# 1/rms of the post norms applied at the copy out of PSUM, with statistics for each token tile

### What does this kernel compute?

```python
def rms_norm(x, g):
    xf = x.astype(jnp.float32)
    y = xf * lax.rsqrt(jnp.mean(xf * xf, axis=-1, keepdims=True) + EPS)
    return (y * g.astype(jnp.float32)).astype(x.dtype)

for i in range(DEPTH):                      # DEPTH = 2
    h = rms_norm(x, g_mix_pre[i])
    ...                                     # projections, attention of 12 + 4 heads
    o = jnp.concatenate([tok, mo], axis=-1) @ w_o[i]
    x = x + rms_norm(o, g_mix_post[i])      # post0, post1
    h = rms_norm(x, g_ffn_pre[i])           # fpre0, fpre1
    gu = h @ w_gate_up[i]
    f = (jax.nn.silu(gu[..., :D_FF_2]) * gu[..., D_FF_2:]) @ w_down[i]
    x = x + rms_norm(f, g_ffn_post[i])      # fpost0, fpost1
```

### What was edited?

Each token tile gets statistics of its own, so GpSimd makes the root of tile 0 while ScalarE squares tile 1. 1/rms is applied when the sums are copied out of PSUM: VectorE takes tile 0 and the first half of tile 1, ScalarE the second half of tile 1. The diagonals are gone and TensorE turns by plain transposes; behind fpost0 the transposes go to banks 4 to 7, and the next projection no longer waits for the additions to free banks 0 to 3. Behind fpost0, VectorE makes the low parts of the next norm between the additions, two tiles behind them, instead of after all eight.

```diff
--- before.py
+++ after.py
@@ -133,7 +133,9 @@
         s += [(f"pre{b}", "fold", 2, D)]
         if b == 1:
             s += [("bk", "dve", TT * KH, HD), ("bq", "dve", TT * QH, HD)]
-        s += [(f"post{b}", "act", 2, D), (f"fpre{b}", "fold", 2, D), (f"fpost{b}", "act", 2, D)]
+        s += [(f"post{b}{t}", "act", 1, D) for t in range(TT)]
+        s += [(f"fpre{b}", "fold", 2, D)]
+        s += [(f"fpost{b}{t}", "act", 1, D) for t in range(TT)]
     at, col, index = {}, 0, {"act": 0, "dve": 0, "fold": 0}
     for n, (name, who, cols, mean) in enumerate(s):
         index[who] += 1
@@ -168,10 +170,10 @@
         if b == 0:
             s.norm_beside_keys(f"pre{b}", "g_mix_pre_2", 8 * b, 2)
         else:
-            s.norm(f"pre{b}", "g_mix_pre_2", 8 * b)
+            s.norm(f"pre{b}", "g_mix_pre_2", 8 * b, lowered=True)
         s.gqa(b)
         s.out(8, f"post{b}")
-        s.ffn(f"fpre{b}", "g_ffn_pre_2", 8 * b, f"fpost{b}")
+        s.ffn(f"fpre{b}", "g_ffn_pre_2", 8 * b, f"fpost{b}", low=GAIN_AT["g_mix_pre_2"] + 8 if b == 0 else None)
 
 
 class Pack:
...
@@ -452,9 +455,10 @@
         mem_x = arena3(A_MEM, KD, S)
         post_rows = arena3(0, TT, D)
 
-        def scaled_sum(k):
-
-            return ps[:, k % BANKS, (k // BANKS) * S:(k // BANKS + 1) * S]
+        def turned_sum(k, end):
+
+            b = k % BANKS + (BANKS if end == "fpost0" else 0)
+            return ps[:, b, (k // BANKS) * S:(k // BANKS + 1) * S]
 
         def bank_of(a, b):
             return a[:, 2 * b:2 * b + 2].rearrange("p k s -> p (k s)")
...
@@ -899,15 +903,18 @@
                     if end.startswith(("post", "fpost")):
                         if self.folds:
                             act.wait_ge(fold_ready, self.folds)
-                        col = STAT[end][3]
                         for t in range(TT):
+                            col = STAT[f"{end}{t}"][3]
                             act.wait_ge(*((sum_done, (BANKS - 1) * self.xs - BANKS + 3) if t == 0
                                           else (unit_used, self.used)))
                             nc.scalar.activation(rows[:, t, :], ps_y[:, t, :], ACT.Square,
-                                                 accum_out=sums[:, col + t:col + t + 1]).then_inc(sum_squared, 1)
-                        self.sums_ += TT
-                        act.wait_ge(sum_squared, self.sums_)
-                        nc.scalar.nop().then_inc(ss_act, 1)
+                                                 accum_out=sums[:, col:col + 1]).then_inc(sum_squared, 1)
+                            self.sums_ += 1
+                            act.wait_ge(sum_squared, self.sums_)
+                            nc.scalar.nop().then_inc(ss_act, 1)
+                        act.wait_ge(rstd_ready, STAT[f"{end}1"][0])
+                        nc.scalar.activation(post_rows[:, 1, HALF[1]], ps_y[:, 1, HALF[1]], ACT.Copy,
+                                             scale=stat(f"{end}1")).then_inc(sum_out_act, 1)
 
                 def out(self, n, end):
                     self.split(n - AHEAD)
@@ -1162,10 +1169,10 @@
                     dve.wait_ge(spread_done, self.spreads)
                     V.tensor_copy(inv_rms, ps[:, bank, 0:S]).then_inc(inv_ready, 1)
 
-                def norm(self, name, g, k0, m=None):
+                def norm(self, name, g, k0, m=None, lowered=False):
 
                     at = GAIN_AT[g] + k0
-                    for k in range(KD):
+                    for k in range(0 if not lowered else KD, KD):
                         self.low(x[:, k, :], at + k, k)
                         if self.u == 0 and k == 3:
                             self.split(1)
...
@@ -1304,31 +1311,36 @@
                     self.u = U0 + 3 * CH + LEAD
                     self.gu += CH
                     self.used += 3 * CH
-                    self.end(end)
+                    self.end(end, low)
 
                 def summed(self, b):
 
                     dve.wait_ge(*((sum_done, (BANKS - 1) * self.xs - BANKS + 2 + b) if b < BANKS - 1
                                   else (unit_used, self.used)))
 
-                def end(self, end):
+                def end(self, end, low=None):
                     self.xs += 1
                     if self.xs == 1:
                         for b in range(BANKS):
                             dve.wait_ge(x_landed[b], 16)
                     if end.startswith(("post", "fpost")):
                         for t in range(TT):
-                            self.sums_ += 1
-                            dve.wait_ge(sum_squared, self.sums_)
-                            V.tensor_copy(post_rows[:, t, :], ps_y[:, t, :]).then_inc(sum_out, 1)
-                        self.diagonal(end)
+                            w = slice(0, D) if t == 0 else HALF[0]
+                            dve.wait_ge(rstd_ready, STAT[f"{end}{t}"][0])
+                            V.tensor_scalar(post_rows[:, t, w], ps_y[:, t, w], stat(f"{end}{t}"), None, ALU.mult
+                                            ).then_inc(sum_out, 1)
                         at = GAIN_AT["g_mix_post_2" if end.startswith("post") else "g_ffn_post_2"] + 8 * int(end[-1])
                         for k in range(KD):
                             self.turns += 1
-                            dve.wait_ge(sum_scaled, self.turns)
-                            V.scalar_tensor_tensor(out=x[:, k, :], in0=scaled_sum(k), scalar=gain[:, at + k:at + k + 1],
+                            dve.wait_ge(sum_turned, self.turns)
+                            V.scalar_tensor_tensor(out=x[:, k, :], in0=turned_sum(k, end), scalar=gain[:, at + k:at + k + 1],
                                                    in1=x[:, k, :],
                                                    op0=ALU.mult, op1=ALU.add).then_inc(x_ready, 1)
+                            if low is not None and k >= 2:
+                                self.low(x[:, k - 2, :], low + k - 2, k - 2)
+                        if low is not None:
+                            for k in range(KD - 2, KD):
+                                self.low(x[:, k, :], low + k, k)
                     else:
                         for b in range(BANKS):
                             self.summed(b)
...
@@ -1734,7 +1747,7 @@
 
                 def bank_free(self, b):
 
-                    if b < BANKS and self.xs:
+                    if b < BANKS and self.xs and not self.turned_away:
                         pe.wait_ge(x_ready, KD * (self.xs - 1) + 2 * (b + 1))
                     if b in self.owner:
                         pe.wait_ge(*self.owner[b])
...
@@ -1904,17 +1917,18 @@
                 def end(self, end):
                     self.xs += 1
                     if end.startswith(("post", "fpost")):
-                        self.outs += TT
-                        pe.wait_ge(sum_out, self.outs)
-                        self.diags += 1
-                        pe.wait_ge(diag_ready, self.diags)
+                        self.outs += 1
+                        self.turned_away = end == "fpost0"
+                        pe.wait_ge(sum_out, TT * self.outs)
                         for k in range(KD):
+                            if k == (BANKS if self.turned_away else BANKS - 1):
+                                pe.wait_ge(sum_out_act, self.outs)
                             if k >= BANKS:
                                 pe.wait_ge(x_ready, KD * (self.xs - 1) + k - BANKS + 1)
                             for t in range(TT):
-                                ins = T.matmul(scaled_sum(k)[:, t * P:(t + 1) * P], post_rows[:, t, k * P:(k + 1) * P],
-                                               diag[:, t * P:(t + 1) * P], start=True, stop=True)
-                            ins.then_inc(sum_scaled, 1)
+                                ins = T.transpose(turned_sum(k, end)[:, t * P:(t + 1) * P],
+                                                  post_rows[:, t, k * P:(k + 1) * P], ident)
+                            ins.then_inc(sum_turned, 1)
 
                 def out_tile(self, k):
 
```

More of the change, by code:

```diff
@@ L197, in columns, with norm @@
         self.units.append(u.reshape(P, UNIT))
-    def norm(self, *_):
+    def norm(self, *_, **__):
         pass
@@ L214, in out, with ffn @@
         self.rows(self.wo.reshape(n, P, D)[self.order].reshape(n * P, D))
-    def ffn(self, name, *_):
+    def ffn(self, name, *_, **__):
         n = int(name[-1])
@@ L384, in build @@
         sum_out = sem("sum_out")
-        sum_scaled = sem("sum_scaled")
+        sum_out_act = sem("sum_out_act")
+        sum_turned = sem("sum_turned")
         turned = sem("turned")
@@ L652, in _, with norm @@
                 spreads = 0
-                def norm(self, name, _g, _k, m=None):
+                def norm(self, name, _g, _k, m=None, lowered=False):
                     self.squares += BANKS
@@ L658, in norm, with ffn @@
                     self.root(name)
-                def ffn(self, name, _g, _k, end, m=None):
```

(10 more changed lines are left out.)

### What did one profiled run look like?

The page is one execution under the profiler, slowest core; times in us unless marked ns, Lnnn a source line. Parts: engine busy times, 40 slices in busy tenths (PEclk is TensorE's granted clock), DMA queues, the critical chain, the costliest instruction groups (busy, mean ns, idle before and its releaser), DMA issues.

```text
span 1771.4 us, 28082 instructions
## 1 busy us (share of the span) xinstructions
PE 1687.7 (95%) x10080; PEld 1470.2 (83%) x10080; DVE 1237.3 (70%) x1810; ACT 953.1 (54%) x1548; POOL 73.5 (4%) x78
## 2 busy tenths in 40 slices
PE   7999999899999999999699999997999998899998
PEld 6999987599999989987579899984788877578887
DVE  5876786347766787675766876758577668767765
ACT  5654553446555555555555654547455445755553
POOL 0100010000000000001200100000000001000000
PEclk9999999999999999999999999999999999999999
DMA  6666554244655456544415665550366654037652
GB/s 220 204 208 189 161 166 144 83 163 157 207 185 178 159 197 201 185 159 155 131 54 168 199 204 189 165 186 25 109 199 196 194 180 132 12 119 220 195 192 93
DMA packets 79329, 287.00 MB, mean 162 GB/s; under 512 B 8848, under 2 KB 9232, under 8 KB 79008
## 3 DMA queue, kind: packets, MB, share of 16 engines
q1 hardware_dynamic: 78336, 282.25, 49.6%
q0 software_dynamic: 608, 3.15, 0.5%
q10 hardware_dynamic: 320, 0.74, 0.1%
HBM read 285.05 MB, written 1.05 MB: 162 GB/s over the span
## 4 chain that ended last, share of the span: by engine, by line
PE 82%; DVE 8%; ACT 5%; DMA 3%; issue 2%; POOL 0%; SPq 0%; ACTq 0%; DVEq 0%; POOLq 0%
PE ps L1828 25%; PE ps L1832 13%; PE ps L1755 9%; PE ps L1800 6%; PE ps L1801 6%; PE ps L1802 6%; PE ps L1813 3%; DMA raw<-units 3%; PE ps L1814 3%; PE ps L1815 3%; PE ps L2164 2%; PE ps L2128 2%; DVE wlo L1097 2%; ACT whi L728 1%; PE ps L1915 1%
## 5 line engine op out<-in xcount | busy, mean ns | idle before, releaser
L1261 DVE TENSOR_TENSOR wlo<-raw,whi 128x1024 fp32r<-128x1024 f32 x380 | 463.7, 1223 | 122.7 <-ACT whi L857 122.0
L1828 PE MATMUL ps<-acts,whi 128*128 128x512 f32 x2016 | 505.9, 393 | 1.7 <-DVE prob L1268 1.0
L857 ACT ACTIVATE whi<-raw 128x1024 fp32r<-128x1024 f32 x380 | 398.2, 1051 | 94.8 <-PE ps L1832 63.9
L1828 PEld LDWEIGHTS ps<-acts,whi 128*128 128x128 f32 x2016 | 365.3, 189 | 69.6 <-DVE prob L1268 1.4
L1832 PEld LDWEIGHTS ps<-acts,wlo 128*128 128x128 f32 x2016 | 275.1, 190 | 19.7
L1097 DVE TENSOR_TENSOR wlo<-raw,whi 128x1024 fp32r<-128x1024 f32 x154 | 187.6, 1236 | 135.4 <-ACT whi L728 134.9
L1832 PE MATMUL ps<-acts,wlo 128*128 128x256 f32 x2016 | 281.1, 282 | 0.0
L728 ACT ACTIVATE whi<-raw 128x1024 fp32r<-128x1024 f32 x154 | 159.5, 1054 | 142.0 <-DMA raw<-units 105.7
L1755 PE MATMUL ps<-whi,acts 128*128 128x512 f32 (+1 forms) x708 | 210.5, 389 | 8.7 <-DVE wlo L1097 2.6
L1800 PE MATMUL ps<-hid_hi,wlo 128*128 128x256 f32 x704 | 199.3, 283 | 0.0
L1801 PE MATMUL ps<-hid_hi,whi 128*128 128x256 f32 x704 | 199.3, 283 | 0.0
(11 more groups left out here) (208 smaller groups left out, 2124.1 us busy)
## 6 DMA issues: line engine op xcount, KB each, us to landing
raw<-units SPq DMA_DIRECT2D x534, 512.0 KB, 4.1
arena<-mem_in POOLq DMA_DIRECT2D x2, 1024.0 KB, 7.9
x<-x_in SPq DMA_DIRECT2D x4, 256.0 KB, 6.2
arena<-mem_in POOLq DMA_DIRECT2D x4, 256.0 KB, 4.9
out<-x SPq DMA_DIRECT2D x4, 256.0 KB, 2.1
const<-const_in ACTq DMA_DIRECT2D x1, 560.0 KB, 5.3
row<-row_in ACTq DMA_DIRECT2D x1, 134.0 KB, 6.3
gain<-gain_in SPq DMA_DIRECT2D x1, 76.5 KB, 1.9
```

The lines of the kernel that those rows point to most:

```text
L857: nc.scalar.activation(whi[:, u % RING, :], raw[:, u % RAW, :], ACT.Copy).then_inc(hi_ready, 1)
L1261: V.tensor_tensor(wlo[:, u % RING, :], raw[:, u % RAW, :], whi[:, u % RING, :].bitcast(F32), ALU.subtract).then_inc(lo_ready, 1)
L1828: T.matmul(ps[:, bank, :], whi[:, slot, w], acts[:, k].rearrange("p e s -> p (e s)"), start=k == 0, stop=False)
```

### What were the times without the change?

| | before |
|---|---|
| median of three runs | 1778.82 us |
| profiled execution: time, span | 1773.2 us, 1771.4 us |
| busy: TensorE, VectorE, ScalarE, GpSimd | 95%, 70%, 54%, 4% |
| chain that ended last, by engine | PE 82%, DVE 8%, ACT 5%, DMA 3%, issue 2% |
| granted clock, mean of the span | 0.987 |
| granted clock, 1265.4 to 1273.4 us (behind post0's sums) | 0.79 |
| granted clock, 1457.3 to 1465.1 us (behind fpost0's sums) | 1.00 |
| granted clock, 1553.0 to 1575.0 us (around the end of post1's sums) | 1.00 |
| granted clock, 1760.2 to 1768.9 us (behind fpost1's sums) | 0.80 |
| squares of one token tile, ScalarE L906 | 1.03 us, and 0.19 us to read the sum |
| mean and root, GpSimd L622 and L625 | 0.19 us and 0.70 us |
| copy of one token tile, VectorE L1323 | 1.22 us |
| two diagonals, VectorE L1156 | 0.47 us |

### What was expected?

TensorE was taken to bound the kernel around all four post norms; gains of 2.2 + 1.1 + 1.2 = 4.5 us, less about 0.5 us, made 4 us (0.2%): 1774.5 us, between 1769 and 1780.

### Did it help?

The kernel needs nearly the same time, 0.41% less.

| | before | changed |
|---|---|---|
| median of seven runs | 1775.96 us (1772.70 to 1779.57) | 1768.42 us (1764.47 to 1773.65) |
| ratio, 95% interval | 1 | 0.9959 [0.9943, 0.9976] |
| profiled execution: time, span | 1773.2 us, 1771.4 us | 1771.4 us, 1769.6 us |
| mean granted clock of the span | 0.987 | 0.982 |

The changed kernel is 7.3 us faster (0.0041 of 1775.96 us; by the interval 4.3 to 10.1 us). The two profiled executions differ by only 1.8 us. Single executions of one kernel lie up to 9 us apart, so this pair is not read as a whole, but gap by gap.

The account below looks back on a forecast made before the run.

Parts of the forecast that it names:

- low parts that VectorE delivers too late: Deduction from the summed gains: low parts and splits that VectorE delivers only about 1 us sooner take off about 0.5 us.
- The start of the turning: Ahead of the turning matmuls: two diagonals (0.47 us) leave, half a scaled copy (about 0.65 us) joins; start about 0.2 us later.
- the price of the turning: In the turning: one instruction replaces two; eight additions, 3.61 us, set the pace; TensorE done about 2.5 us after its start.
- The end: Very end of the kernel: additions started sooner and back to back gain about 1.2 us.
- Post1: Gap behind the second out projection: gain of about 1.1 us.
- post0: Gap behind the first out projection: gain of about 2.2 us.
- Behind fpost0: Behind the first feed-forward block: projection can begin 1.6 us sooner, but waits for the fold, which comes no sooner; gain 0.
- The way to the other side: TensorE's clock stays lower into the next stage, up to 3 us in each of three places: 1784 us; slower with 0.05.

### Why the prediction had the right mechanism and too small a gain

**The main cause.** The kernel is faster because TensorE turns the post norms' rows by plain transposes. With matmuls against the identity in their place and all else as changed, it took 0.9994 [0.9979, 1.0009] of the time before. With the transposes alone put into the kernel before, it took 0.9957 [0.9940, 0.9973]. That kernel still makes the diagonals and waits for them, and leaves 1/rms of the post norms out; that the changed values do not matter for the time is assumed. The whole change took 0.9959 [0.9943, 0.9976].

**Where it shows.** The four gaps behind the last sums add up to 50.73, 52.80 and 51.36 us in the three traces with matmuls. They add up to 47.82, 46.74, 47.74 and 47.30 us in the four with transposes that start no later: 51.6 against 47.4 us in the mean, 4.2 us less. The feed-forward blocks between the gaps stay at 178.1 us each in all of these traces, so the 0.5 us that the prediction took off for low parts that VectorE delivers too late does not show there.

**The start of the turning.** The prediction had it 0.2 us later, for half a scaled copy in place of two diagonals. TensorE's idle time ahead of it stayed at 2.94 to 2.96 us. The root of one column took 0.55 to 0.58 us on GpSimd where that of two took 0.69 to 0.73 us, which pays for most of the difference. That the scaled copies cost nothing hangs on statistics for each tile: with the first copy held back until both roots were there, the idle time was 4.15 us in each gap and the kernel about 3.6 us slower than the changed one.

**The step that failed: the price of the turning.** The prediction took the eight additions as the pace, at 3.61 us. In the kernel before, these 3.61 us were themselves TensorE's pace (its turning took 3.81 us). Freed of it, VectorE does eight in 3.23 us. The larger part is the clock, which the prediction priced only where one trace had shown a dip. From the start of the turning to the end of the eighth addition, wherever the eight additions stand in one row and the turning starts on time:

| granted clock of that stretch | turned by matmuls | turned by transposes |
|---|---|---|
| 1.00 | 4.33 to 4.36 us (5 times) | 3.68 us (once) |
| lower | 5.68 to 6.00 us at 0.71 to 0.75 (6 times) | 3.67 to 4.19 us at 0.50 to 0.73 (13 times) |

So a gap saves 0.7 us here at the full clock and 1.5 us or more with a dip. At the lower of the two levels, 1.2 GHz, the matmuls deliver a pair every 0.86 us and VectorE waits 0.37 us at each, so that eight additions took 4.45 to 5.24 us. With transposes they took 3.23 to 3.47 us, and no longer where TensorE was at the lower level throughout. In the other direction, the prediction had TensorE done 2.5 us after its start; with transposes it took 2.60 to 3.67 us.

TensorE: Matmul & The Clock Gate, a page of the Trainium skill, says in its section Terms that the transpose mode of this chip is 4 times as fast for FP32. The traces show less: 16 tiles by matmuls took 3.81 us at the full level, 0.24 us each, and eight plain transposes in an earlier stage were followed by the next matmul after 0.79 us (233.91 to 234.70 us), 0.10 us each, 2.4 times as fast.

**One trace was taken for every execution.** The prediction booked the clock dips that a single trace happened to show. In a second trace of the same kernel some lay elsewhere: post1's gap 14.04 us instead of 12.50 us, fpost0's 14.85 instead of 13.22 us, the end 9.80 instead of 11.18 us. So what a gap gains is not one number. The end gained 2.0 us against an execution with a dip and 0.6 us against one without; 1.2 us had been forecast, and the means give 1.1 us (10.28 to 9.17 us). Post1 went from a mean of 13.02 to 12.03 us (1.1 us forecast), post0 from 14.04 to 12.60 us (2.2 us forecast). Fpost0 went from 14.29 to 13.61 us (0 forecast), at clocks too different to call that a gain.

**Behind fpost0** the prediction said that low parts made between the additions, and transposes into other banks, gain nothing, because TensorE must wait for the fold of the squares. For these two moves that held. The projection began 5.74 us after the last sum instead of 7.76 us, but the weight load behind the fold waited 2.10 instead of 0.18 us, and with this part undone the kernel took 0.9962 of the time before, as the changed kernel did beside it. The reason given, that the fold does not come sooner, held only with the low parts between the additions: 12.84 us after the last sum, against 12.94 us before. With transposes and the low parts behind all additions it was done after 12.29 and 12.32 us, 0.6 us sooner; this too is the additions' pace.

**The way to the other side.** The prediction named a clock that stays at its lower level into the next stage as the way to a slower kernel. That did happen. By the table above the turning met a lower clock 13 times out of 14 with transposes and 6 times out of 11 with matmuls. Behind post1's turning in the changed kernel the next stage's first matmuls took 0.41 us or more at a granted clock of 0.53 (1576 to 1577 us), and 0.28 us once it was 1.00:

```profile
1576.20 0.42 PE L1860 MATMUL ps<-acts,whi 128*128 128x256 f32 x1
...
1577.01 0.28 PE L1860 MATMUL ps<-acts,whi 128*128 128x256 f32 x1
```

That gap was 12.20 and 12.29 us long all the same, against 12.50 us before at a granted clock of 1.00. With the transposes alone and the clock at 1.00 it was 11.30 us. The dip took back about 1 us there, by this comparison of two kernels, and did not turn the sign.

**The sum.** 4 us were forecast, 1774.5 us (1778.82 less 4 would be 1774.8 us), with a lower bound of 1769 us; the time was 1768.42 us. The timed runs gave 7.3 us, with an interval that begins at 4.3 us. Part of the distance is the base: the sum was taken from a median of 1778.82 us over three runs, which over seven is 1775.96 us. 0.9959 of 1778.82 us would be 1771.5 us, inside the range.

The gaps gave 4.2 us in the traces, close to the forecast sum, and that is in part luck: the executions with matmuls that were traced had fewer dips than usual. Their mean granted clock was 0.987 or 0.988 and their mean time 1773.7 us, where the 35 executions timed beside them had 0.985 and a median of 1775.4 us. The four with transposes took 1768.9 us in the mean, close to their medians near 1768.4 us. The timed executions of the kernel before (64, in the experiments) and of the kernels with transposes that start no later (37), by the mean granted clock of their span, with the number of executions in brackets:

| granted clock | before: mean time | with transposes: mean time |
|---|---|---|
| 0.983 | 1779.5 us (6) | 1771.7 us (3) |
| 0.985 | 1776.2 us (16) | 1769.1 us (8) |
| 0.987 | 1772.9 us (14) | 1767.3 us (8) |

A straight line through all 64 gives 1.4 us for each 0.001 of clock, one through the 37 gives 0.7 us. So the gain is larger where the clock is lower, as the stretches of the turning show too, and traced executions of the kernel before that lie 0.002 above the usual clock hide 2 to 3 us of it. Even at 0.987 the distance is 5.6 us, more than the gaps account for. Outside the four gaps the traces took 1720.3 us in the mean with matmuls and 1719.7 us with transposes, and single ones lie from 1715.1 to 1722.1 us, too far apart to show where the rest is gained. That part stays open.

### What carries over to other kernels?

Where TensorE's result only has to be turned, apply the scale on the engine that copies the rows and turn with plain transposes: two instructions become one, and eight additions behind them took 3.23 us, and no more than 3.47 us when the clock had dipped. When a step's duration is read from a trace, look at what paced it: eight additions in 3.61 us, with TensorE's matmuls running all along beside them, were not VectorE's own speed. For gains of a few microseconds, take two traces of the kernel before, since dips move from gap to gap and made these gaps 1.4 to 1.6 us longer each, and compare the traced executions' granted clock with that of the timed ones.

### What did the runs show of the hardware?

The same program, run twice, had its clock dips partly in other gaps: 0.88, 1.00, 1.00, 0.85 in one execution and 0.88, 0.89, 0.88, 1.00 in the other. Pauses of 2.95 us ahead of the turning stood in front of both kinds, so the pause alone does not tell whether the clock falls in a gap.

What a dip costs depends on what TensorE does in it. From the start of the turning to the last addition, a lower clock made the matmuls' 4.3 us into 5.7 to 6.0 us, and the transposes' 3.7 us into 4.2 us at most.
